# Down projection as seven block products of half size in a two-layer encoder step on one Trainium2 core

### What is the reference?

```python
D_MODEL, D_FF, DEPTH = 1024, 2816, 2

def swiglu(x, w_gate_up, w_down):
    gate, up = jnp.split(x @ w_gate_up, 2, axis=-1)
    return (jax.nn.silu(gate) * up) @ w_down

for l in range(DEPTH):
    ...                                   # attention of layer l, added to h
    h = h + swiglu(rms_norm(h, g_ffn[l]), w_gate_up[l], w_down[l])
y = rms_norm(h, g_final)
```

### What was edited?

The product of the hidden values (1024 prompt rows x 2816 features) and the weights (2816 x 1024) is cut in two in each dimension: upper and lower rows, first and second half of the features (11 slices each, `FC`), left and right 512 columns. Seven products of blocks of half size (`DOWN`) take the place of eight. Each runs over 11 slices, one per step; a step loads one block of 128 x 512 weights (two in the seventh and fifth product) and splits it and the features of four row tiles. The ninth tile, the streams, goes through the plain four products as a fifth tile of a step. Sums of blocks of features and weights are made on GpSimd (those of the seventh product's weights on VectorE). The sums of the products are carried from one product to the next in PSUM; three products are also copied to SBUF and added to or taken from `h` by GpSimd. The weights have five slots (`WS`), the split features two (`XS`); all hidden values are kept in SBUF. The final norm takes the tiles in another order. The core of the diff:

```diff
-    QF = (6, 6, 5, 5)
-    NQ = len(QF)
-    DRAW, HRAW, RAW = 5, 3, 3
+    RAW = 3
+    FC = FT // 2
+    DOWN = (1, 2, 7, 6, 4, 5, 3)
+    STEPS = len(DOWN) * FC
+    WITH_STREAMS = (1, 2, 5, 3)
+    UPPER, LOWER = (0, 1, 4, 5), (2, 3, 6, 7)
+    WS, XS = 5, 2
+    G1, G2 = (6, 7, 0, 2), (1, 3, 5, 4)
+    XG = ((0, 1), (1, 3), (3, 5), (5, 7), (7, 8), (8, 10), (10, 12), (12, 15), (15, 18), (18, 22))
+    YG = ((0, 4), (4, 11), (11, 12), (12, 17), (17, 22))
...
+    def product_of(s):
+        return DOWN[s // FC]
+    def step(p, c):
+        return FC * DOWN.index(p) + c
+    def tiles_in(s):
+        return 5 if product_of(s) in WITH_STREAMS else 4
...
+        def hidden_of(s):
+            p, c = product_of(s), s % FC
+            f, u = {1: (c, 0), 2: (FC + c, 0), 7: (c, 1), 6: (c, 1), 4: (FC + c, 1), 5: (c, 0), 3: (FC + c, 0)}[p]
+            parts = [(hidden_part(f, u)[:, 0:WC], slice(0, WC))]
+            if p in WITH_STREAMS:
+                parts = [(hidden_part(f, 0), slice(0, HALF)), (hidden_part(f, 1)[:, WC:], slice(HALF, WC + P))]
+            return parts
+        def weight_blocks(s):
+            p, c = product_of(s), s % FC
+            b11, b12, b21, b22 = ((u * FC + c, slice(v * WC, (v + 1) * WC)) for u in range(2) for v in range(2))
+            return {1: (b11,), 2: (b21,), 7: (b22, b12), 6: (b11,), 4: (b21,), 5: (b12, b11), 3: (b22,)}[p]
+        def weight_loads(s):
+            return 16 * sum(len(weight_blocks(x)) for x in range(s % WS, s + 1, WS))
+        def weight_source(s):
+            return tsum[:, s % FC, :] if product_of(s) in (7, 6, 4) else ws_raw[s % WS][:, 1, :]
...
+                def load_down(s):
+                    if s >= WS:
+                        sp.wait_ge(down_done, step_done(s - WS))
+                    for half_, (f, cols) in zip((1, 0), weight_blocks(s)):
+                        sp.dma_start(ws_raw[s % WS][:, half_, :], wd_v[:, f, cols]).then_inc(dw_in[s % WS], 16)
...
+                def third_x(c):
+                    pool.wait_ge(hx_in[group(XG, c)], 32)
+                    pool.wait_ge(hy_in[group(YG, c)], 16)
+                    low = hidden_part(c, 1)[:, 0:WC]
+                    pool.tensor_tensor(out=low, in0=hidden_part(c, 0)[:, 0:WC], in1=low, op=ALU.subtract
+                                       ).then_inc(s3_made, 1)
+                def second_x(c):
+                    pool.wait_ge(dxl_ready, step(7, c) + 1)
+                    pool.wait_ge(hy_in[group(YG, FC + c)], 16)
+                    low = hidden_part(c, 1)[:, 0:WC]
+                    pool.tensor_tensor(out=low, in0=hidden_part(FC + c, 1)[:, 0:WC], in1=low, op=ALU.subtract
+                                       ).then_inc(s2_made, 1)
+                def first_x(c):
+                    pool.wait_ge(s2_made, c + 1)
+                    up = hidden_part(c, 0)[:, 0:WC]
+                    pool.tensor_tensor(out=up, in0=up, in1=hidden_part(c, 1)[:, 0:WC], op=ALU.add).then_inc(s1_made, 1)
...
+                def weight_sum(s):
+                    c, raw_ = s % FC, ws_raw[s % WS]
+                    pool.wait_ge(dw_in[s % WS], weight_loads(s))
+                    if product_of(s) == 5:
+                        ins = pool.tensor_tensor(out=raw_[:, 1, :], in0=raw_[:, 1, :], in1=raw_[:, 0, :], op=ALU.subtract)
+                    else:
+                        pool.wait_ge(dwl_ready, s - FC + 1)
+                        ins = pool.tensor_tensor(out=tsum[:, c, :], in0=tsum[:, c, :], in1=raw_[:, 1, :],
+                                                 op=ALU.add if product_of(s) == 6 else ALU.subtract)
+                    ins.then_inc(t_made, 1)
...
+                for c in range(FC):
+                    third_x(c)
+                for n in range(12):
+                    add_first(n)
+                for x in range(step(7, 0), step(3, 0)):
+                    p, c = product_of(x), x % FC
+                    if step(6, 0) <= x + 4 < step(3, 0):
+                        weight_sum(x + 4)
+                    if p == 7:
+                        second_x(c)
+                        if c < 7:
+                            first_x(c)
+                    if p == 6:
+                        if c < 4:
+                            first_x(7 + c)
+                        elif c < 8:
+                            take_seventh(c - 4)
+                    if p == 4 and 2 <= c < 6:
+                        add_both(c - 2)
+                    if step(4, 7) <= x < step(4, 7) + FC:
+                        fourth_x(x - step(4, 7))
...
+                def weight_high(s):
+                    p = product_of(s)
+                    if p in (1, 2, 3):
+                        act.wait_ge(dw_in[s % WS], weight_loads(s))
+                    elif p == 7:
+                        act.wait_ge(t3_made, s % FC + 1)
                     else:
+                        act.wait_ge(t_made, s - step(6, 0) + 1)
+                    act.activation(ws[s % WS][:, 0, :], weight_source(s), ACT.Copy).then_inc(dwh_ready, 1)
+                def hidden_high(s):
+                    p, c = product_of(s), s % FC
+                    if p in (1, 2):
+                        act.wait_ge(hx_in[group(XG, c if p == 1 else FC + c)], 32)
+                    elif p == 4:
+                        act.wait_ge(hy_in[group(YG, FC + c)], 16)
+                    else:
+                        act.wait_ge({7: s3_made, 6: s2_made, 5: s1_made, 3: s4_made}[p], c + 1)
+                    if s >= XS:
+                        act.wait_ge(down_done, step_done(s - XS))
+                    for src, cols in hidden_of(s):
+                        last = act.activation(xs[s % XS][:, 0, cols], src, ACT.Copy)
+                    last.then_inc(dxh_ready, 1)
...
+                for x in range(2, STEPS):
+                    if x + 2 < STEPS:
+                        weight_high(x + 2)
+                    hidden_high(x)
+                    if x in (step(2, 0), step(6, 0), step(4, 0)):
+                        for j in range(4):
+                            keep_product(product_of(x - 1), j)
+                    if end and x - step(3, 3) in (0, 2, 4, 6):
+                        n = (x - step(3, 3)) // 2
+                        if n == 0:
+                            act.wait_ge(s4_made, 4)
+                            act.wait_ge(dxl_ready, step(5, 4))
+                        act.wait_ge(d22_done, n + 1)
+                        end.squares(act, n)
...
+                def third_weight(c):
+                    s = step(7, c)
+                    dve.wait_ge(dw_in[s % WS], weight_loads(s))
+                    dve.tensor_tensor(tsum[:, c, :], ws_raw[s % WS][:, 1, :], ws_raw[s % WS][:, 0, :], ALU.subtract
+                                      ).then_inc(t3_made, 1)
+                def weight_low(s):
+                    dve.wait_ge(dwh_ready, s + 1)
+                    dve.tensor_tensor(ws[s % WS][:, 1, :], weight_source(s), f32(ws[s % WS][:, 0, :]), ALU.subtract
+                                      ).then_inc(dwl_ready, 1)
+                def hidden_low(s):
+                    dve.wait_ge(dxh_ready, s + 1)
+                    for src, cols in hidden_of(s):
+                        last = dve.tensor_tensor(xs[s % XS][:, 1, cols], src, f32(xs[s % XS][:, 0, cols]), ALU.subtract)
+                    last.then_inc(dxl_ready, 1)
...
+                for x in range(2, STEPS):
+                    if product_of(min(x + 3, STEPS - 1)) == 7:
+                        third_weight((x + 3) % FC)
+                    if x + 2 < STEPS:
+                        weight_low(x + 2)
+                    hidden_low(x)
+                    if x == step(2, 0):
+                        streams_out(0)
+                    if x == step(7, 0):
+                        streams_out(1)
+                    for p, after in ((2, 7), (4, 5)):
+                        if 0 <= x - step(after, 0) < 4:
+                            block_out(p, x - step(after, 0))
+                    if x == step(3, 0):
+                        for j in range(4):
+                            block_out(5, j)
+                    if end and x - step(3, 5) in (0, 2, 4):
+                        end.scaled(dve, (x - step(3, 5)) // 2)
+                for j in range(4):
+                    block_out(3, j)
+                    if end:
+                        end.scaled(dve, 3 + j)
+                streams_out(2)
...
+                def down(s):
+                    p, c = product_of(s), s % FC
+                    pe.wait_ge(dwl_ready, s + 1)
+                    pe.wait_ge(dxl_ready, s + 1)
+                    x, w = xs[s % XS], ws[s % WS]
+                    for j in range(tiles_in(s)):
+                        if c == 0:
+                            bank_free(p, j)
+                        part = slice(j * P, (j + 1) * P)
+                        first, last = (c == 0 and (p in (1, 7, 4) or (p == 5 and j == 4))), c == FC - 1
```

(181 more changed lines are left out.)

174 lines of the change are left out of this document (64 added, 110 removed).

### What did one profiled run look like?

The page is one execution under the profiler, slowest core; times in us unless marked ns, Lnnn a source line. Parts: engine busy times, 40 slices in busy tenths (PEclk is TensorE's granted clock), DMA queues, the critical chain, the costliest instruction groups (busy, mean ns, idle before and its releaser), DMA issues. The chain is left out here.

```text
span 3100.5 us, 47313 instructions
## 1 busy us (share of the span) xinstructions
PE 2941.4 (95%) x17916; PEld 2656.7 (86%) x17916; DVE 1519.6 (49%) x2776; ACT 1094.4 (35%) x2284; POOL 903.7 (29%) x1170
## 2 busy tenths in 40 slices
PE   8999799979899999999989997999799999999998
PEld 7777689868899999988878886888679999998887
DVE  3222188875645555533332211888566555554333
ACT  4222277752422222311133222777233222222112
POOL 1000098844344445200000000332344444441000
PEclk9999899989999999999999998999899999999999
DMA  4799577744452222342126985876432222216222
GB/s 150 174 220 245 157 267 254 246 141 123 157 169 65 85 65 78 135 149 79 47 82 190 250 208 169 289 251 221 134 104 72 65 86 65 86 51 222 80 74 87
DMA packets 477553, 448.93 MB, mean 145 GB/s; under 512 B 42080, under 2 KB 400512, under 8 KB 473104
## 3 DMA queue, kind: packets, MB, share of 16 engines
q1 hardware_dynamic: 477328, 445.90, 47.3%
HBM read 293.76 MB, written 165.81 MB: 148 GB/s over the span
## 5 line engine op out<-in xcount | busy, mean ns | idle before, releaser
L212 PE MATMUL ffn_bank<-ffn_x,ffn_w 128*128 128x320 f32 (+1 forms) x2464 | 736.4, 299 | 20.3 <-DVE ffn_p L2034 6.2
L213 PE MATMUL ffn_bank<-ffn_x,ffn_w 128*128 128x320 f32 (+1 forms) x2464 | 734.0, 298 | 0.0
L214 PE MATMUL ffn_bank<-ffn_x,ffn_w 128*128 128x320 f32 (+1 forms) x2464 | 733.8, 298 | 0.0
L212 PEld LDWEIGHTS ffn_bank<-ffn_x,ffn_w 128*128 128x128 f32 x2464 | 472.2, 192 | 23.4 <-issue 14.2
L213 PEld LDWEIGHTS ffn_bank<-ffn_x,ffn_w 128*128 128x128 f32 x2464 | 472.2, 192 | 0.1
L214 PEld LDWEIGHTS ffn_bank<-ffn_x,ffn_w 128*128 128x128 f32 x2464 | 472.2, 192 | 0.0
L213 PE MATMUL ffn_bank<-ffn_wd,ffn_hid 128*128 128x512 f32 x792 | 308.1, 389 | 0.0
L212 PE MATMUL ffn_bank<-ffn_wd,ffn_hid 128*128 128x512 f32 x792 | 308.1, 389 | 0.0
L214 PE MATMUL ffn_bank<-ffn_wd,ffn_hid 128*128 128x512 f32 x792 | 308.1, 389 | 0.0
L2059 DVE TENSOR_TENSOR ffn_hid<-ffn_hraw,ffn_hid 128x768 fp32r<-128x768 f32 (+1 forms) x72 | 64.3, 893 | 322.9 <-ACT ffn_hid L1873 322.9
L1873 ACT ACTIVATE ffn_hid<-ffn_hraw 128x768 fp32r<-128x768 f32 (+1 forms) x72 | 57.0, 791 | 406.1 <-PE ffn_bank L214 392.7
(11 more groups left out here) (263 smaller groups left out, 6269.8 us busy)
## 6 DMA issues: line engine op xcount, KB each, us to landing
ffn_raw<-in_w_gate_up SPq DMA_DIRECT2D x88, 512.0 KB, 5.3
ffn_draw<-in_w_down SPq DMA_DIRECT2D x44, 512.0 KB, 4.8
ffn_ar<-attn_turned SPq DMA_DIRECT2D x36, 512.0 KB, 5.3
fox_ks<-k_split SPq DMA_DIRECT2D x16, 1088.0 KB, 5.0
band_ks<-k_split SPq DMA_DIRECT2D x16, 1088.0 KB, 5.0
hidden<-ffn_s SPq DMA_DIRECT2D x44, 288.0 KB, 2.1
hidden<-ffn_u SPq DMA_DIRECT2D x44, 288.0 KB, 2.3
ffn_hraw<-hidden SPq DMA_DIRECT2D x32, 384.0 KB, 4.6
```

Source lines behind the costliest of these rows:

```text
L212: pe.matmul(out, xh, wh, start=first, stop=False)
L213: pe.matmul(out, xh, wl, start=False, stop=False)
L214: return pe.matmul(out, xl, wh, start=False, stop=last)
```

### What were the times without the change?

| | us |
|---|---|
| time, median of 3 runs | 3098.71 |
| profiled execution, span | 3100.5 |
| TensorE (PE) busy | 2941.4 (95%) |
| VectorE (DVE) busy | 1519.6 (49%) |
| ScalarE (ACT) busy | 1094.4 (35%) |
| GpSimd (POOL) busy | 903.7 (29%) |
| first down projection, first and last matmul start | 1304 to about 1574 |
| second down projection, last matmul start | 3088.7 |

### What was predicted before the run?

The prediction took TensorE to bound both down projections before the change. Stalls of 39 us against 30 gained in each stage lose 9, 18 in both, giving 3117 us, between 3085 and 3150.

### Did it help?

| | before | after |
|---|---|---|
| time, median of 4 runs (lowest to highest), us | 3100.59 (3098.56 to 3104.2) | 3195.9 (3189.46 to 3200.23) |
| profiled execution, span, us | 3100.5 | 3197.3 |
| matmuls of the down projections | 2376 | 2112 |
| down projection, first to last matmul, us | 269.3 and 269.3 | 321.6 and 317.7 |

A forecast was written before the change was run, and what follows sets the result against it.

The forecast's parts named there:

- 39 us lost in each stage: Down projections: forecast stalls of the seventh product, the sixth and fourth, and the rest, against 30 us gained in each stage.
- The gain of 60 us on the path: Both down projections: 264 fewer matmuls at 0.226 us each save 60 us, all on the path, if TensorE stays fed.
- 18 us a stage: Seventh product: TensorE's step x waits for a later step's weight load and three subtractions, losing 18 us over eleven steps.
- the 28 that the prediction worked out as its upper end: Seventh product: two steps last up to 10.5 us instead of 5.4, up to 2.5 us a step, 28 in eleven.
- The sixth and fourth products are paced by load, GpSimd sum, copies and subtraction: Sixth and fourth products: this chain paces three steps at 9.6 us instead of 8.1, 11 us lost over 22 steps.
- the 2.2 us for two copies and a subtraction: Sixth and fourth products: estimated time of two ScalarE copies and a subtraction within the chain that paces the steps.
- The fifth product, bulk loads queued ahead of weights, and a longer tail of norms take some 10: Rest of each stage: one joint term of some 10 us for the fifth product, queued bulk loads and final norms.
- both rows hold contention: Seventh product: reason for taking 18 us instead of 28, as the load and subtraction times used already included contention.

### Why was the prediction right in direction and wrong in size?

The prediction was 3117 us, between 3085 and 3150, slower with a chance of 0.62. The change makes the kernel slower, from 3100.6 to 3195.9 us, because the small products could not be fed: 264 fewer matmuls save 60 us, and TensorE loses 160 us in idle time and at half clock in two down projections that had lost none before. The prediction had 39 us lost in each stage; it was 82 and 78. The largest single cause is the sums of blocks on GpSimd: with all of them cut to 8 of 512 columns the kernel took 3130.65 us, some 67 us less. With the bulk loads also spread between the weight loads and one VectorE operation moved, it took 3062.32 us, less than before the change.

- *The gain of 60 us on the path: right.* A product with GpSimd idle ran 165 matmuls in 37.40 us without a stall, 0.227 us each; 0.226 was forecast.
- *In the seventh product VectorE takes a weight difference for step x+3 ahead of the splits for step x, and so waits for a load that started two steps earlier; 18 us a stage: the mechanism was right, the size by luck.* That product lost 19.3 and 19.6 us. But the operation stands three steps ahead, so the same wait already fills the end of the second product, where the prediction had none of it: the second product's last four steps lost 10.7 and 11.4 us, the seventh's first eight 16.3 and 16.5. Together that is 27 and 28 us, near the 28 that the prediction worked out as its upper end and then cut to 18. In it are some 10 us a stage of steps at half clock, which the prediction did not have; the load and the subtractions cost less than assumed. With the difference moved behind the features' low part the kernel took 3164.13 us, the seventh product lost 11.4 us and those last four steps 6.0 and 5.5.
- *The sixth and fourth products are paced by load, GpSimd sum, copies and subtraction; 11 us a stage: right in kind, too small.* They lost 19.8 and 16.1. The weight sum took 1.47 us on average, inside the 1.3 to 1.7 that were assumed; the 2.2 us for two copies and a subtraction are more than the 791 and 893 ns at 768 columns that it started from give at 512 (1.65), and the trace has about 1.9. What was missing is that GpSimd had other sums to do in the same steps. With all sums narrow but those of the weights, the two products lost 14.3 and 14.7, near the forecast; with all narrow, 1.4 and 3.4.
- *"The fifth product, bulk loads queued ahead of weights, and a longer tail of norms take some 10": the step that failed.* In place of some 10 us a stage, the first, second and fifth products lost 42.9 and 42.6, and the tail cost 3 us once. The fifth alone lost 9.6 and 7.1 us. The first and second, to which the prediction gave no term of their own, lost 33.3 and 35.5. In the first, a 256 KB weight block stood behind 3.3 MB and cost an 8 us gap; loading those 3.3 MB slice by slice took 6 and 8 us out of the product and brought the kernel to 3178.31 us. In the second, besides the waits for the weight difference, VectorE was the pace of four or five steps: with GpSimd adding without a break its splits of a step took 4.69 us instead of about 1.6, and TensorE's steps as long: about 5 and 6 us lost. With only the 23 early GpSimd operations narrow, which nothing there waits for, those steps went back to 3.40 us and the kernel to 3176.19 us.
- *The vector operations were priced one by one, with contention as a reserve inside a range.* The mean of 986 ns for a subtraction of 512 columns, read before the change, mixes operations of 0.67 to 1.78 us. In the second product, beside a GpSimd that never paused, one took 1.78 to 1.79. The prediction cut a term down because "both rows hold contention", when the change raised GpSimd's busy time in these stages from almost none to 144 of 322 us in the first.
- *The clock was not in the sum.* The gaps lowered the granted clock to 0.5; the lengthened steps hold 39 of the 160 us. They are a consequence: with the gaps gone, the clock stayed at 1.00.

Not settled: how the 65 to 70 us of GpSimd divide exactly between the slowed VectorE and the sums' own time, since executions differ by several microseconds in where gaps fall; and the last 26 us.

### What carries over to other kernels?

Fewer matmuls pay only if the operands of each step can be made in the step's new, shorter time: write down, for each step, what every engine has to do in it, and price VectorE's operations with GpSimd as busy as it will be after the change. A prefetch depth of n slots is worth only what the program order of the splitting engines leaves of it: an operation for step x+3 ahead of one for step x turned five slots into two here, and its wait began three steps before the product that it serves. In one in-order queue, cut bulk loads into pieces that fit into the slack of the small load behind them.

### What did the runs show of the hardware?

A VectorE subtraction of 128 x 512 with both inputs in SBUF took 0.69 us alone and 1.78 to 1.79 us in turn with GpSimd sums of 128 x 512, ten of them in 15.82 us; 576 and 64 columns together went from 0.89 to 3.06 us. The slowing was mutual: such a GpSimd sum took 1.28 us at the shortest and up to 1.79 in turn with VectorE. In the same stretch a VectorE add with one input in PSUM took its usual 0.68 us. The Trainium skill, page "SBUF — State Buffer", section "Who interferes with whom", says that a VectorE instruction with two SBUF inputs contends with a GpSimd instruction that reads SBUF, and calls the port pair that they share an exclusive lock; this trace agrees, as each subtraction took 1.1 us longer, most of a GpSimd sum. It also says that an instruction with at most one SBUF input, outside the two-port modes, does not contend, and the 0.68 us agree.

A 256 KB load behind 3.3 MB in the same queue landed 9.2 us after it was issued, against a median of 2.8. The Trainium skill, page "DMA: Bandwidth & Descriptors", section "Two DMAs through the same engine are not ordered", says that descriptors of one queue on one DMA engine start in order; the late landing agrees with that, though no run here shows single descriptors. Whether a second queue would have helped was not tried.

TensorE's granted clock fell from 2.4 to 1.2 GHz after it had been idle for 2 to 8 us between steps of 2.7 to 5.1 us, and came back while it worked; matmuls of 512 columns then started every 0.43 us instead of 0.23. It did not fall each time: after 2.3 us of idle time late in the seventh product it stayed. In the run with the three causes undone, where no idle time in these stages was over 1.8 us, it did not fall in them.
